# Four of the six gated output tiles of a head are transposed by DMA transfers instead of TensorE

**Profiler page.** How to read it: one execution, slowest core, us unless ns; L and a number is a source line. 1 busy time by engine, 2 the same in 40 slices (tenths; PEclk the granted TensorE clock), 3 DMA queues, 4 the chain that set the end, 5 groups by cost and what they waited for, 6 DMA issues and landing times.

```text
span 1608.0 us, 27355 instructions; the slowest of 8 cores (1604.7 to 1608.0 us)
## 1 busy us (share of the span) xinstructions
PE 1570.3 (98%) x9222; PEld 876.1 (54%) x9310; DVE 804.2 (50%) x1510; ACT 468.2 (29%) x923; POOL 258.0 (16%) x468
## 2 busy tenths in 40 slices
PE   5999999999999999999999999999999999999997
PEld 2555566655664455556665566445555566556653
DVE  3566673256222856668424622276666852472226
ACT  1555521113110055552111311005555211131100
POOL 2122211012110322221101210022222110021102
PEclk9999999999999999999999999999999999999999
DMA  9945865569863698587565986369955877578521
GB/s 186 154 79 92 170 111 86 85 119 190 148 100 54 125 192 185 103 200 113 86 98 105 185 144 105 53 131 177 204 119 110 154 138 114 87 137 144 101 45 79
DMA packets 61671, 201.17 MB, mean 125 GB/s; under 512 B 6880, under 2 KB 8544, under 8 KB 61536
## 3 DMA queue, kind: packets, MB, share of 16 engines
q0 software_dynamic: 40752, 149.70, 58.5%
q1 hardware_dynamic: 20208, 48.66, 9.2%
q10 hardware_dynamic: 576, 1.05, 0.3%
HBM read 329.11 MB, written 19.96 MB: 217 GB/s over the span
## 4 chain that ended last, share of the span: by engine, by line
PE 89%; DVE 6%; issue 3%; DMA 1%; POOL 1%; ACT 0%; DVEq 0%; ACTq 0%; POOLq 0%
PE P L934 19%; PE P L552 14%; PE P L818 12%; PE P L739 11%; PE P L991 9%; PE P L840 8%; PE P L517 7%; PE P L692 2%; PE P L640 2%; PE P L897 2%; DVE sb_stat L866 1%; PE P L670 1%; DMA sb_xT<-xT 1%; DVE sb_RA L900 1%; POOL sb_stat L876 1%
## 5 line engine op out<-in xcount | busy, mean ns | idle before, releaser
L934 PE MATMUL P<-sb_R,sb_W 128*128 128x384 bf16 x2112 | 345.2, 326 | 0.0
L934 PEld LDWEIGHTS P<-sb_R,sb_W 128*128 128x128 bf16 x2112 | 206.3, 98 | 135.7
L188 POOL DMA_DIRECT2D sb_W<-wb x278 | 152.4, 552 | 759.4 <-PE P L934 281.5
L552 PE MATMUL P<-sb_W,sb_xT 128*128 128x512 bf16 x1072 | 251.1, 379 | 2.0 <-issue 0.4
L739 PE MATMUL P<-sb_xT,sb_W 128*128 128x384 bf16 x1152 | 196.0, 326 | 0.0
L552 PEld LDWEIGHTS P<-sb_W,sb_xT 128*128 128x128 bf16 x1104 | 106.0, 98 | 121.0 <-issue 2.8
L517 PE MATMUL P<-sb_xT,sb_W 128*128 128x384 bf16 x768 | 143.7, 333 | 18.3 <-ACT sb_xT L1031 10.6
L739 PEld LDWEIGHTS P<-sb_xT,sb_W 128*128 128x128 bf16 x1152 | 110.9, 98 | 72.1 <-issue 1.2
L833 DVE TENSOR_TENSOR sb_scr<-P,sb_scr 128x384 f32<-128x384 f32 x96 | 53.2, 556 | 192.6 <-PE P L840 160.9
L939 ACT ACTIVATE sb_scr<-P 128x384 f32<-128x384 f32 x132 | 64.4, 490 | 242.8 <-PE P L934 242.8
L818 PE MATMUL P<-sb_xT,sb_W 128*128 128x384 bf16 x768 | 133.1, 326 | 0.0
(11 more groups left out here) (96 smaller groups left out, 1696.0 us busy)
## 6 DMA issues: line engine op xcount, KB each, us to landing
sb_W<-wb POOLq DMA_DIRECT2D x278, 512.0 KB, 9.9
sb_xres<-xp SPq DMA_DIRECT2D x16, 512.0 KB, 12.2
sb_xres<-sret SPq DMA_DIRECT2D x16, 512.0 KB, 15.3
ss_o<-sb_xres SPq DMA_DIRECT2D x16, 512.0 KB, 8.9
yp<-sb_RA SPq DMA_DIRECT2D x15, 512.0 KB, 3.1
sb_lnp<-lnp SPq DMA_DIRECT2D x12, 512.0 KB, 10.1
sb_xT<-xT POOLq DMA_DIRECT2D x5, 768.0 KB, 15.9
sb_cst<-cs SPq DMA_DIRECT2D x6, 384.0 KB, 8.5
```

The costliest lines, as they stand in the source:

```text
L188: self.E[q].dma_start(out=o, in_=i).then_inc(self.dsem[key], 16)
L552: S.pe([(lambda kc=kc: nc.tensor.matmul(P[b][:, :], xtile(s, kc, t), ws[kc // 4][:, kc % 4, :], start=(kc == 0), stop=(kc == 7)), [wc_(s, ...
L934: S.pe([(lambda kc=kc: nc.tensor.matmul(P[b][:, 0:n], w[:, kc, ji * 128:ji * 128 + 128], hT(kc, c0, c0 + n), start=(kc == 0), stop=(kc == 7)),
```

**Starting point.**

| what | value |
|---|---|
| time, median of 3 runs | 1610.19 us (1608.97 to 1610.97) |
| the profiled execution's own time | 1609.0 us |
| its span, slowest core | 1608.0 us (cores from 1604.7) |
| TensorE matmul (PE) busy | 1570.3 us, 98% |
| VectorE busy | 804.2 us, 50% |
| ScalarE busy | 468.2 us, 29% |
| GpSimd busy | 258.0 us, 16% |
| granted TensorE clock, mean by core | 0.997 to 0.999 |
| chain that ended last | PE 89%, DVE 6%, issue 3%, DMA 1%, POOL 1% |
| HBM traffic over the span | 217 GB/s |

**Reference program.**

```python
q, k, v, g, cb, cc, cx, gr, gc = jnp.split(x @ w_in, SPLIT_IDX, axis=-1)
o, S = retention(rotary(q), rotary(k) * DK ** -0.5, v, S0, chunk_len)  # 4 heads, value width 512
o = o * lax.rsqrt(jnp.mean(o * o, axis=-1, keepdims=True) + RMS_EPS)   # per head
r = (silu(g) * o.reshape(B, L, 2048)) @ w_ret_out                      # gated output, then 2048 -> 1024
c = (cb * conv3(cc * cx)) @ w_conv_out
h = layer_norm(ALPHA * x + (sigmoid(gr) * r + sigmoid(gc) * c) @ w_o)
y = layer_norm(ALPHA * h + swiglu(h))
```

**Modification.** For tiles 1 to 4 of each head the gated output is written to one of eight tiles laid in the region `LNP`, and a transfer issued by SyncE transposes it straight into `goT`; no TensorE transposes, PSUM bank or ScalarE copy are used for it. Tiles 0 and 5 are transposed on TensorE as before. As `LNP` is in use until the last of these transfers has read, `load_ln(0)` is issued after the last `og_tr` of the stage. Over three stages, 48 of 72 tiles go by transfer.

```diff
-    def dma(self, q, key, pairs, reads=(), writes=()):
+    def dma(self, q, key, pairs, reads=(), writes=(), turn=False):
...
-            self.E[q].dma_start(out=o, in_=i).then_inc(self.dsem[key], 16)
+            (self.E[q].dma_start_transpose if turn else self.E[q].dma_start)(out=o, in_=i).then_inc(self.dsem[key], 16)
...
+        ogd = V3(LNP, 0, 8, 512, BF16)
+        BYDMA = (1, 2, 3, 4)
...
             def gated():
-                S.op("dve", lambda: nc.vector.scalar_tensor_tensor(out=og(t % 2), in0=P[b][:, :], scalar=stat[:, c + 1:c + 2],
+                ob, so = og_slot(h, t)
+                S.op("dve", lambda: nc.vector.scalar_tensor_tensor(out=ob(so), in0=P[b][:, :], scalar=stat[:, c + 1:c + 2],
                                                                    in1=gg(t % 3), op0=ALU.mult, op1=ALU.mult),
-                     reads=[f"P{b}", sc(c + 1), gg.c(t % 3)], writes=[og.c(t % 2)])
+                     reads=[f"P{b}", sc(c + 1), gg.c(t % 3)], writes=[ob.c(so)])
...
+        def og_slot(h, t):
+            if t in BYDMA:
+                return ogd, (4 * h + BYDMA.index(t)) % 8
+            return og, t % 2
+
         def og_tr(s, h, t):
+            if t in BYDMA:
+                ob, so = og_slot(h, t)
+                ci = chunk_of(s, t)
+                o = t * 128 - CHUNKS[s][ci][0]
+                tt = (o, o + 128)
+                goT = goTc[s][ci]
+                S.dma("sp", f"gt{so}", [(goT((4 * h, 4 * h + 4), *tt), ob(so))], reads=[ob.c(so)], writes=[goT.c((4 * h, 4 * h + 4), *tt)], turn=True)
+                return
             b = bank()
...
-            load_ln(0)
             conv.pop(0)()
             conv.pop(0)()
             og_tr(s, *prev)
+            load_ln(0)
```

**Effect.** Faster: a run takes 0.56% less time than it did.

The changed kernel took 1600.21 us (median of 6 runs, 1597.54 to 1603.76), the kernel before 1609.58 us beside it (6 runs, 1607.85 to 1611.89): a ratio of 0.9944, 95% interval 0.9928 to 0.996, so 9.4 us less.

A forecast was written before the change was run, and what follows sets the result against it. TensorE was taken to bound the kernel while heads run: 1610.2 us less 10.8 us (48 slots of 0.225 us) gives 1599.4 us, with a little added for waits 1600 us, range 1596 to 1614 us.

The forecast's parts named there:

- the step that carried the forecast: Head stages: 48 of 72 groups of four transposes leave TensorE, each worth a slot of about 0.225 us, 10.8 us in all.
- ScalarE's copies are worth nothing: Head stages: the 48 ScalarE copies also go, but ScalarE is not on the path, so nothing was counted for them.
- waits that the filler had hidden: TensorE: a little added for waits its filler had hidden, taking the sum from 1599.4 to 1600 us.
- have a long time before their result is read: Transfers: the projection reading their result comes only after the heads and the rest of the convolution; no size given.
- Their price: Head stages: 48 transfers, 6.3 MB, take 19 to 40 us of all sixteen DMA engines; even three times that fits.
- The adverse case that I had named: Head stages: transposing takes 200 to 400 us of DMA engines, weights come late, some 1630 us; chance of slower 0.20.

**Why the prediction was right.**

The main cause of the 9.4 us is that 48 groups of four transposes left TensorE's instruction stream, in stages in which TensorE is the only engine without slack. This was the step that carried the forecast: 0.225 us of pipeline slot for each group, not the 0.39 us that a group's own record shows, 10.8 us in all. Measured: each of the three head stages became 3.6 us shorter on a core at full clock (157.4 to 153.8 us in the second), 10.7 us together. It was shown by leaving the transfers out: with no transfer at all and ScalarE copying the tiles untransposed, all eight cores kept these head stages, and the time was 0.9933 of the time before. Adding the transfers, with the same ring of eight tiles, while TensorE kept its transposes gave 1.0012 (0.9995 to 1.003), so the transfers and the ring by themselves bring nothing.

That ScalarE's copies are worth nothing was right for the sum: with ScalarE copying the 48 tiles in place of the transfers the stretch from the first transpose to the end was 0.6 us longer, outside the head stages. I had also set aside about 0.6 us for waits that the filler had hidden. No such wait came; instead waits behind the layer norm became shorter by about 1 us, so that a core at full clock gained 11.7 us from the first transpose to the end. Why those waits changed by a few tenths each was not traced.

That the transfers have a long time before their result is read was right: TensorE never waited for it. Their price was mis-sized. I had put 19 to 40 us of all sixteen DMA engines from the rates of ordinary transfers. The share of the hardware queue rose by 54 us with transposing; with plain transfers of the same bytes it went from 9.2% of 1608.0 to 11.2% of 1595.5 us, by 31 us. 6.29 MB in 54 us is 117 GB/s. The Trainium skill, "DMA: Bandwidth & Descriptors", section "Latency and other measured facts", gives 261 GB/s for a transposing DMA on one kernel, with a non-contiguous middle dimension; these transfers, among other traffic, reached less than half of that. On cores without the pauses told next the size did not matter to the time, since the head stages had the room.

The adverse case that I had named, a late weight stream that makes TensorE wait for 20 us, did not occur: once the kernel had started, no core of the changed kernel waited more than 0.3 us for a weight block, in either of its two profiles. What does threaten the gain is another effect: TensorE pauses in the middle of groups of matmuls, waiting for no semaphore that the profile shows. In the first profile of the changed kernel no core did so for over 0.3 us; when the same kernel was profiled again, three of eight cores did, for 1.2 to 2.7 us. With all six tiles by transfer it was 2.6 to 12.7 us on six cores, and the kernel took 1600 to 1624 us; the two cores without a pause did gain another 4.8 us by the 24 further tiles. The pauses end soon after TensorE's next instructions have come: 17 of the 18 pauses of over 1 us ended 1.3 to 1.8 us after a 16 KB block had landed on the instruction queue whose blocks follow the number of TensorE's instructions. No such pause stands in a profile without transposing transfers. That these transfers are what delays the blocks, by crowding the DMA engines, is an inference from this and not shown by itself. The Trainium skill, "Runtime: NRT & Kernel Launch", section "Instruction fetch mechanics", says that each sequencer fetches its next block of instructions by a DMA queue of its own, at a cost that is mostly hidden. The trace agrees in the kernel before, where 79 blocks landed and no such pause is longer than 0.3 us after the start; the 18 pauses are where the cost was not hidden.

The measured 9.4 us lies below the 11.7 us that a core at full clock gained. In the first profile of the changed kernel die 0 fell to a granted clock of 0.81 in short stretches of the head stages and lost 4.7 to 7.1 us of the gain; the slowest core sets the time. In a later comparison the same kernel showed no such dips and a ratio of 0.993 (0.9912 to 0.9949). The dips appeared with transposing transfers in one comparison, with die 0 the lower in each of its six executions, and not in the later one; whether the transfers made them more likely, or that die of that chip is prone to them, stays open. So the match of 1600.2 us with the forecast 1600 us is in part luck: the waits shrank by about 1 us where 0.6 us more had been allowed for, and the clock of die 0 took several us back. The start of the kernel, which differs between cores by several microseconds (first transpose at 51.0 to 58.2 us in that profile), adds to the spread.

**What to carry to other kernels.**

Where one engine is busy all the time in a stage, a small job taken off it is worth its slot in the pipeline, the time until the next instruction starts, not the duration of its record. Look for one whose result is needed late, and give it to transfers only in the amount that the DMA engines can take: here 48 transposing transfers paid, and with 72 the pauses for late instruction blocks took back more than the further slots gave. Give such transfers a ring deep enough for their latest landing, since with four tiles instead of eight VectorE, and TensorE behind it, waited for the ring.

**What the runs showed of the hardware.**

Issuing a transposing transfer took SyncE 1.38 us in the median (1.19 to 10.07 us, core 0), a plain one of the same 128 KB 0.59 us (0.59 to 10.37 us, core 6). Landing of a transposing transfer took 2.4 to 20.7 us on the slowest core of the changed kernel's first profile, up to 36.5 us on core 6 of its second, and up to 38.5 us with 72 transfers; of a plain one it took 2.3 to 23.3 us.

TensorE appears to stop for its own instructions. They came in blocks of 16 KB, in most cases within about 1 us (0.96 us in the median); the longest took 2.75 us in the profiles without transposing transfers and 11.48 us with all six tiles by transfer.

A pause of TensorE can cost twice: after 2.70 us of it the granted clock of the following 10 us was 0.91, and after 8.2 us it was 0.52 in the window of the pause. After a pause of 2.66 us on another core the clock stayed at 1.00. The granted clock of a die also fell for moments while TensorE had been fully busy, on all four cores at about the same time. It fell to 0.81, not to the 0.5 of a pause: from 582 to 587 us it was 0.81 on all four cores of die 0 and 1.00 on core 6.
